# Block compression of a hybrid decoder step: contraction over tokens and half the features, pages loaded without transposes, products in runs of eight among the query tiles

**Trace summary.** The page is one execution under the profiler, slowest core; times in us unless marked ns, Lnnn a source line. Parts: engine busy times, 40 slices in busy tenths (PEclk is TensorE's granted clock), DMA queues, the critical chain, the costliest instruction groups (busy, mean ns, idle before and its releaser), DMA issues. The chain is left out here.

```text
span 2142.8 us, 35069 instructions
## 1 busy us (share of the span) xinstructions
PE 2039.9 (95%) x13618; PEld 1977.3 (92%) x13618; DVE 1069.5 (50%) x1589; ACT 876.5 (41%) x1280; POOL 104.1 (5%) x156
## 2 busy tenths in 40 slices
PE   6999999999899999999997999999999999999897
PEld 4998889889799999999995999999999999999895
DVE  4332345232466666465337555634455543455455
ACT  5332355332333444443335444432444432354443
POOL 0000030222000000000000000000000000000000
PEclk9998599999899999999998999999999999999997
DMA  7665653666555555576751555555555555555452
GB/s 212 178 172 151 165 160 92 175 168 199 167 139 139 150 137 140 155 203 179 199 144 52 148 147 156 140 153 141 155 148 145 156 138 156 143 153 150 118 141 86
DMA packets 535233, 324.02 MB, mean 151 GB/s; under 512 B 7841, under 2 KB 522322, under 8 KB 534392
## 3 DMA queue, kind: packets, MB, share of 16 engines
q1 hardware_dynamic: 518848, 272.12, 46.7%
q0 software_dynamic: 11024, 44.96, 6.7%
q10 hardware_dynamic: 5288, 5.93, 0.8%
HBM read 304.99 MB, written 22.04 MB: 153 GB/s over the span
## 5 line engine op out<-in xcount | busy, mean ns | idle before, releaser
L1008 DVE TENSOR_TENSOR wlo<-raw,whi 128x2048 fp32r<-128x2048 f32 x261 | 598.4, 2293 | 881.7 <-ACT whi L568 881.7
L1481 PE MATMUL ps<-hH,whi 128*128 128x320 f32 x2752 | 871.0, 316 | 13.3 <-issue 4.9
L1481 PE MATMUL ps<-hL,whi 128*128 128x320 f32 x2752 | 854.5, 311 | 0.0
L1481 PE MATMUL ps<-hH,wlo 128*128 128x320 f32 x2752 | 854.4, 310 | 0.0
L568 ACT ACTIVATE whi<-raw 128x2048 fp32r<-128x2048 f32 x261 | 499.3, 1913 | 732.1 <-PE ps L1481 625.5
L1481 PEld LDWEIGHTS ps<-hH,whi 128*128 128x128 f32 x2752 | 521.0, 189 | 27.2 <-issue 17.7
L1481 PEld LDWEIGHTS ps<-hL,whi 128*128 128x128 f32 x2752 | 521.4, 189 | 0.8
L1481 PEld LDWEIGHTS ps<-hH,wlo 128*128 128x128 f32 x2752 | 520.6, 189 | 0.0
L1481 PE MATMUL ps<-aH,whi 128*128 128x320 f32 x704 | 218.4, 310 | 2.6 <-DVE aL L1425 2.6
L1481 PE MATMUL ps<-aL,whi 128*128 128x320 f32 x704 | 217.9, 310 | 0.0
L1481 PE MATMUL ps<-aH,wlo 128*128 128x320 f32 x704 | 217.8, 309 | 0.0
(11 more groups left out here) (298 smaller groups left out, 1820.6 us busy)
## 6 DMA issues: line engine op xcount, KB each, us to landing
raw<-in_w_up SPq DMA_DIRECT2D x88, 1024.0 KB, 5.6
raw<-in_w_in SPq DMA_DIRECT2D x85, 1024.0 KB, 5.5
raw<-in_w_down SPq DMA_DIRECT2D x32, 1024.0 KB, 5.9
raw<-in_w_out SPq DMA_DIRECT2D x16, 1024.0 KB, 5.9
raw<-in_w_down SPq DMA_DIRECT2D x16, 768.0 KB, 5.0
raw<-in_w_branch_a SPq DMA_DIRECT2D x16, 512.0 KB, 4.0
raw<-in_w_branch_b SPq DMA_DIRECT2D x16, 512.0 KB, 5.3
merge_gates<-mgate ACTq DMA_DIRECT2D x32, 160.0 KB, 2.0
```

The costliest lines, as they stand in the source:

```text
L1008: TT(wlo[:, slot], raw[:, slot], whi[:, slot].bitcast(F32), ALU.subtract).then_inc(lo_ready, 1)
L1481: ins = pe.matmul(out, ww[:, slot, w, :], xx[:, k, :], start=(start and q == 0 and p_ == 0), stop=(stop and q == last and p_ == 2), skip_g ...
```

**Old kernel.**

| what | value |
|---|---|
| median of 3 runs | 2146.97 us (2143.66 to 2149.77) |
| profiled execution: time, span | 2144.27 us, 2142.8 us |
| TensorE busy, share of the span | 2039.9 us, 95% |
| weight loads (PEld) | 1977.3 us, 92% |
| VectorE / ScalarE / GpSimd | 50% / 41% / 5% |
| DMA | 324 MB, mean 151 GB/s |
| mean granted TensorE clock | 0.963 |

**Reference program.**

```python
D_MODEL, SEQ, DEC_BATCH, DEC_SEQ, PAST_LEN, PAGE_SIZE, NSA_BLOCK, NSA_HD = 2048, 256, 8, 8, 256, 128, 64, 128
def compress_blocks(kv, pe, w1, w2):            # kv (b, length, 2, G, HD), pe (64, 2, HD)
    kc = kv[:, :n_cmp * 64].reshape(b, n_cmp, 64, 2, G, HD)
    hid = silu(einsum('bnlcgd,lcde->bncge', kc + pe[:, :, None, :], w1))   # sum over token l and feature d
    out = einsum('bncge,cef->bncgf', hid, w2)
    return out[:, :, 0], out[:, :, 1]
def decoder_layer(x, past, ...):
    h = rmsnorm(x, ln1)
    (q_a, kvc, kvs, kvw, g_nsa, q_b, f_b, i_b, og_b, g_mrg) = split(h @ w_in)
    # prompt: kvc_full = kvc;  samples: kvc_full = concat(cache pages of kvc, kvc)
    o_a = nsa_mixer(...)      # compressed, selected and window branches, gated by sigmoid(g_nsa)
    o_hg = hgrn2(...)         # recurrent branch
    x1 = x + rmsnorm((sig(g_A) * (o_a @ w_a) + sig(g_B) * (o_hg @ w_b)) @ w_o)
    return x1 + rmsnorm(conv_ffn(rmsnorm(x1)))
```

**Modification.**

- The compression contracts over (token, half of the features): partition p holds token p % 64 and feature half p // 64. `blocks` is [128, c, group, 37, 64], where column 36 of a group holds `pe`. A product takes one feature index d of both halves: weights `w1[:, c, d]` and `w1[:, c, d+64]` on the two halves of the partitions, moving 73 columns (72 blocks and one for `pe`). There are 64 x 2 = 128 products. The `pe` column of the result is added as a bias in the silu (`hpe`).
- Cache pages go from memory straight to `blocks`: 4 DMAs from POOL's queue for each page (2 blocks x 2 feature halves, 64 KB each in runs of 256 B). The page transposes, their DVE additions and the copies of `pe4` are gone. The prompt's blocks come from `kvtok` by 8 DMAs; 2 more load `pe`.
- `w1` has four buffers of its own, 16 chunks of 512 KB (two DMAs of 64 partitions each, rows of 4 KB), in SP's queue between the weight loads. The eight compression tiles leave the ring and are no longer split.
- PE runs the products in runs: four runs of four in the gate tile, then two runs of eight in each of the first seven query tiles, after k = 3 and k = 11. The last query tile has none.
- The gate tile is moved between the 12 key/value and the 8 query tiles. Its low part lies in the same weights (columns 32 to 63), which makes 32 products in place of 48; a matrix `fold` adds the halves and turns them.
- The token transposes of key/value tile m-1 stand inside the gemm of tile m.
- `att_const` is loaded in three parts, one of them (`bias_s`) after the compression, since a `w1` buffer lies there.

```diff
-N_GATE = N_A
-N_CMP = N_GATE + 1
-N_MG = N_CMP + 8
+N_KV = 12
+N_GATE = N_KV
+N_MG = N_A + 1
+CHUNKS = 16
@@ SyncE
+            def w1_chunk(ch):
+                c, q = ch // 8, ch % 8
+                if ch >= 4:
+                    sp.wait_ge(w1_used, ch - 3)
+                for dh in range(2):
+                    sp.dma_start(w1_buf[ch % 4][HALF * dh:HALF * dh + HALF],
+                                 a["cmp_w1"][0, :, c, HALF * dh + 8 * q:HALF * dh + 8 * q + 8, :]
+                                 ).then_inc(w1_in[ch % 4], 16)
             load(N_GATE, N_GATE % 2, tile_src(w_in, slice(0, D), COL_GATE))
-            for c in range(2):
-                for q in range(4):
-                    n = N_CMP + 4 * c + q
-                    load(n, n % 2, a["cmp_w1"][0, 16 * q:16 * q + 16, c].rearrange("l d e -> d l e"), direct=True)
+            w1_chunk(0)
+            w1_chunk(1)
+            for q in range(8):
+                load(N_KV + 1 + q, (N_KV + 1 + q) % 2, tile_src(w_in, slice(0, D), q * P))
+                if q == 0:
+                    sp.wait_ge(tok_ps, 4)
+                if q < 7:
+                    w1_chunk(2 * q + 2)
+                    w1_chunk(2 * q + 3)
@@ GpSimd
+            def cmp_page(i, b, pg):
+                idx = po.value_load(ptab[0:1, ds(i, 1)], min_val=0, max_val=N_PHYS - 1)
+                for half in range(2):
+                    for dh in range(2):
+                        po.dma_start(by_half[HALF * dh:HALF * dh + HALF, ds(b + 1, 1), 2 * pg + half]...,
+                            cmp_pages[ds(idx, 1), :, half, :, HALF * dh:HALF * dh + HALF]...
+                            ).then_inc(blocks_in, 16)
+            with po.Fori(0, 2) as b:
+                for pg in range(2):
+                    cmp_page(b * 2 + pg, b, pg)
+            ...
+            for i in range(4, 16):
+                po.wait_ge(used, 1 + 2 * (i - 4) // 3)
+                cmp_page(i, i // 2, i % 2)
+            po.wait_ge(tok_ok, 4)
+            for b in range(NBLK):
+                for dh in range(2):
+                    ...   # prompt blocks from kvtok
@@ ScalarE
+            for m in range(N_KV):
+                evacuate(m, m)
+                if m < N_KV - 1:
+                    tokens(m)
+            ...
+            for m in range(N_KV, N_A):
+                evacuate(m, m + 1)
+                if m == N_KV + 2:
+                    hidden(0)
+                if m == N_KV + 6:
+                    hidden(1)
@@ TensorE
+            def inner(step):
+                ch, dd = step // 8, step % 8
+                c, d = ch // 8, step % HALF
+                if dd == 0:
+                    pe.wait_ge(w1_in[ch % 4], 32 * (ch // 4 + 1))
+                if step == 0:
+                    pe.wait_ge(blocks_in, 16 * (2 + 4 * 16 + 2 * NBLK))
+                ins = product(ps[:, 2 + c, 0:NCMP + 1], w1_buf[ch % 4][:, dd, :],
+                              blocks[:, c].rearrange("p g n d -> p d (g n)")[:, d, 0:NCMP + 1],
+                              start=(d == 0), stop=(d == HALF - 1))
+                if dd == 7:
+                    ins.then_inc(w1_used, 1)
+            for m in range(N_KV):
+                ...
+                    tile_part(m, m, 0, 8)
+                    tokens(m - 1)
+                    tile_part(m, m, 8, KT)
+            for q in range(4):
+                for k in range(4 * q, 4 * q + 4):
+                    for p_, xx in enumerate((hH, hL)):
+                        ins = product(ps[0:HALF, 4, 0:T], whi[:, N_GATE % 2, k, 0:HALF], xx[:, k, :], ...)
+                for i in range(4):
+                    inner(4 * q + i)
+            for q in range(8):
+                m, n = N_KV + q, N_KV + q + 1
+                pe.wait_ge(free[m % 2], m // 2)
+                for k in range(KT):
+                    tile_part(n, m, k, k + 1)
+                    if q < 7 and k in (3, 11):
+                        for i in range(8):
+                            inner(16 + 16 * q + (k // 8) * 8 + i)
+                    ...   # tokens(11), fold, pick, and in the last tile after k = 11 the products with w2
+            pe.wait_ge(tok_ok, N_KV)
+            pe.wait_ge(cc_ok, 2)
+            pe.wait_ge(gsel_ok, 1)
+            for par in range(2):
+                pe.wait_ge(free[par], N_A // 2)
```

More of the change, by code:

```diff
@@ L315, in layer @@
     ptab_in = S("ptab_in")
-    page_in = [S(f"page_in{i}") for i in range(4)]
-    pe_in, pe_ps, pe_ok, page_ps, page_ok = S("pe_in"), S("pe_ps"), S("pe_ok"), S("page_ps"), S("page_ok")
+    blocks_in, w1_used, bias_in = S("blocks_in"), S("w1_used"), S("bias_in")
+    w1_in = [S(f"w1_in{i}") for i in range(4)]
     hid_sg, hid_ok, cc_ps, cc_ok = S("hid_sg"), S("hid_ok"), S("cc_ps"), S("cc_ok")
@@ L443, in _ @@
             po.dma_start(w2[:], a["cmp_w2"][0].rearrange("c e f -> e c f")).then_inc(w2_in, 16)
[L444 to L459, removed]
+            for i in range(4, 16):
[3 more added lines that the diff above has]
+            for b in range(NBLK):
+                for dh in range(2):
+                    src = kvtok[BLK * (b % 2):BLK * (b % 2) + BLK, b // 2, 0:4 * P]
+                    po.dma_start(
+                        by_half[HALF * dh:HALF * dh + HALF, 0, b],
+                        src.rearrange("p (c d) -> p c d", c=4)[:, :, HALF * dh:HALF * dh + HALF]
+                        ).then_inc(blocks_in, 16)
+            po.dma_start(cat[:, 0:CA["bias_s"].start], a["att_const"][:, 0:CA["bias_s"].start]).then_inc(cat_in, 16)
+            po.dma_start(cat[:, CA["bias_s"].stop:], a["att_const"][:, CA["bias_s"].stop:]).then_inc(cat_in, 16)
             po.wait_ge(tok_ok, 12)
@@ L625, in _, with evacuate, tokens @@
             act.wait_ge(xt_out, 16)
-            def evacuate(n, u, i=None):
-                split_after(u, i, 4)
+            def evacuate(m, n):
+                split_after(n)
                 act.wait_ge(used, n + 1)
[L629 to L654, removed]
+                act.activation(kvq[:, m, :], ps[:, m % 2, 0:T], ACT.Copy).then_inc(free[m % 2], 1)
+            def tokens(f):
                 act.wait_ge(tok_ps, f + 1)
@@ L1079, in _ @@
                 c0 = (k % 2) * 24 + (k // 2) * 12
-                V.add(TT(gtmp[:, k, :], ps[:, 1, c0:c0 + 12], cat_["head"], ALU.mult))
+                V.add(TT(gtmp[:, k, :], ps[:, 6, c0:c0 + 12], cat_["head"], ALU.mult))
             V.sync()
             dve.tensor_reduce(gate_s[:], gtmp[:].rearrange("p k (h r) -> p k r h", r=3), X, ALU.add).then_inc(gsel_ok, 1)
+            for n in range(N_GATE + 1, N_A + 1):
+                split_after(n)
+                if n == N_GATE + 3:
+                    hidden(0)
+                if n == N_GATE + 7:
+                    hidden(1)
             dve.wait_ge(gsel_ok, 1)
@@ L1512, in _ @@
                     ins.then_inc(rsb_ps, 1)
-            pe.wait_ge(pe_in, 16)
             pe.wait_ge(par_ok, 1)
-            for c in range(2):
-                ins = pe.transpose(ps[:, 1, 384 + c * BLK:384 + c * BLK + BLK], pe_row[:, c, :], ident[0:BLK, 0:BLK])
-            ins.then_inc(pe_ps, 1)
             pe.wait_ge(rsb_ok, 1)
[L1521 to L1531, removed]
-                    gemm(n, n % 2, ps[:, n % 2, 0:T], hH, hL, all16)
@@ L1534, in turn @@
-            def turn(j):
-                for u in range(4):
-                    pe.wait_ge(free[u % 2], j * 2 + (1 + (u + 2) // 2))
-                    gemm(j * 4 + (4 + u), u % 2, ps[:, u % 2, 0:T], hH, hL, all16)
-                    pe.wait_ge(page_in[u], j * 16 + 16)
-                    if later(j):
-                        pe.wait_ge(page_ok, j * 4 + (u - 2))
-                    for c in range(4):
-                        ins = pe.transpose(ps[:, 4 + u, c * P:c * P + P], page[:, u, c * P:c * P + P], ident)
-                    ins.then_inc(page_ps, 1)
@@ L1546, in _ @@
-            turns(pe, N_A // 4 - 1, turn)
-            pe.wait_ge(lo_ready, N_GATE + 1)
-            for k in range(KT):
-                for p_, (ww, xx) in enumerate(((whi, hH), (whi, hL), (wlo, hH))):
-                    ins = product(ps[0:24, 2, 0:T], ww[:, N_GATE % 2, k, 0:24], xx[:, k, :],
-                                  start=(k == 0 and p_ == 0), stop=(k == 15 and p_ == 2))
-            ins.then_inc(used, 1)
-            pe.wait_ge(free[0], N_A // 2)
-            pe.wait_ge(free[1], N_A // 2)
@@ L1557, in _ @@
-            pe.wait_ge(page_ok, 17)
-            blocks = kcT[:].rearrange("p (c g) s (b l) -> p c l (g s b)", c=2, l=BLK)
-            for c in range(2):
-                for q in range(4):
-                    n = N_CMP + 4 * c + q
-                    pe.wait_ge(loaded[n % 2], n // 2 * 16 + 16)
-                    for l in range(16):
-                        ins = product(ps[:, c, 0:NCMP], raw[:, n % 2, l, :], blocks[:, c, 16 * q + l, :],
-                                      start=(q == 0 and l == 0), stop=(q == 3 and l == 15))
-                    ins.then_inc(used, 1)
-                    if n == N_CMP:
```

(18 more changed lines are left out.)

150 lines of the change are left out of this document (92 added, 58 removed).

**Predicted.** PE was taken as the bound, working nearly throughout, with a 76.4 us stretch mostly at half clock or idle. Terms from -76.4 to +28.9 us summed to -44.9, giving 2101 us from a median of 2147.0; range 2092 to 2121.

**After the run.** Change in run time: -1.8%.

The changed kernel takes 2106.3 us (median of 4 runs, 2101.1 to 2107.7) against 2145.3 us (4 runs, 2143.5 to 2149.8): a ratio of 0.9823, interval 0.9803 to 0.9842. 39.0 us were won. The sum of the forecast had named 44.9, its time was 2101 us and its range 2092 to 2121. The profiled execution took 2107.65 us.

A forecast was written before the change was run, and what follows sets the result against it.

The forecast's parts named there:

- The sum of the forecast: All PE work removed and added up to the first merge gate product: -44.9 us.
- The stretch from 195.3 to 271.7: Gate tile's end to first merge gate product: 76.4 us go, some 60 at half clock and 9 idle.
- The step: Compression runs among the gemms: clock stays at 1.00, since an idle time stood before the fall at 195.3.
- The second rival: Clock does not hold among the runs: 77 us lost, 2176 us; chance 0.03 whole, 0.06 in part.
- the third: Weight tiles late behind `w1` chunks, 1 to 2 us in each of seven tiles: 2107 to 2113 us; chance 0.05.
- The sign named for the clock: Granted clock 1.00 in every window from 45 to 220 us, at most a short fall behind the last query tile.
- I take 0.107: Time in us of each of 256 compression records at full clock: 27.4 us, range 25.6 to 37.6.
- Cost nothing: POOL's page loads: all issued at 109, landed at some 114, wanted by PE at 130 us, 16 us to spare.
- a part priced only by its transposes: Token transposes among the gemms, 12 x 3, 0.35 us each time: +4.2 us.
- The end: Behind the last query tile: PE waits 2.9 us for ACT, scores take 1.6: +4.5 us, and 1.5 for the clock.
- the first rival: A 256 B DMA piece costs 56 ns, twice one of 512 B; PE stalls 21 us: 2123 us; chance 0.08.
- 226.8: Forecast start in us of the first merge gate product, told as about 227 in place of 271.71.

The follow-up runs named there:

- one_block: Changed kernel with the last 112 compression products in one block in the first query tile, `w1` chunks 4 to 15 not loaded; 2106.1 us (one run).
- idle_block: Changed kernel, 112 compression products in one block ahead of the first query tile behind an idle wait, `w1` chunks 4 to 15 not loaded; 2133.1 us.
- before_fill_all: Kernel before plus 32 unused 320-column products at PE's wait ahead of the compression and 14 ahead of each following quarter; 2140.0 us, ratio 0.9976.
- cols37: Changed kernel with compression products moving 37 columns in place of 73, except at the first and last feature index; 2101.7 us.
- pages_paced: Changed kernel with page i loaded only after 1 + i // 2 tiles were used, none before some 48 us; 2107.5 us, ratio 0.9833 to before.
- copy_first: Changed kernel with ScalarE copying the last query tile and scaling q ahead of the split of tile 22; 2102.1 us, ratio 0.9804 to before.
- before_fill: Kernel before plus 32 unused 128x320 products where PE waits 4.44 us ahead of the compression; 2142.1 us, ratio 0.9983.
- paced_copy: Changed kernel with later, paced page loads and ScalarE's copy of the last query tile ahead of the split; 2103.9 us, ratio 0.9804 to before.

**Why the prediction was right, and by what it missed.**

- **Place and mechanism: right.** The stretch from 195.3 to 271.7 was the whole stake, and the end shifted with the first merge gate product: 1870.9 us behind it where 1871 had been named.
- **The clock: right, and now shown.** The step said that the idle time, not the small products, brought the clock down, and that products of 72 columns do not raise it. `one_block` and `idle_block` show both halves, and in the kernel before the clock fell inside the wait. It also follows that the interleaving is not what keeps the clock up while PE does not wait. The second rival did not come, and neither did the third: PE waited for nothing from 60 us to the end of the last query tile. The sign named for the clock, 1.00 in every window from 45 to 220, failed only at 54 to 58 us, behind the wait in tile 1.
- **What the clock alone is worth: not asked in the prediction.** The sum removed 76.4 us and put back what was left. `before_fill_all` gives a floor: 8.8 us came with the clock. For the rest there is an account, but no run that divides it: the loads no longer hold PE up, since 16 chunks are fetched beside query tiles with 320-column work, and the serial pieces are gone (the waits of 4.4 and 3.7 us, the page work).
- **The record's duration: the mis-sized term.** "I take 0.107", half of what it took at half clock. It measured 0.1206 in a run of eight and 0.114 in a run of four: 14 x 2.02 + 4 x 1.01 = 32.3 us in place of 28.9, 3.4 us too little. The range given for it, 0.10 to 0.147, held it. A duration taken at half clock is not to be halved. `cols37` shows that at full clock the moving columns count; why 0.2146 at half clock is less than twice 0.1206, and why a record takes longer in a longer run, stays open.
- **"Cost nothing" for the first pages: wrong.** The text priced POOL's instructions and the landing at 114 us, and the weights' share of the engines from 34 to 109 us on average. It did not look at 33 to 52 us alone, where the store of x, two weight tiles and five pages (19 of their DMAs) want the engines together. Tile 2 was issued at 36 and split at 51.9; PE waited 4.80 us, and 12 products behind it ran at 0.27 us (54.49 to 57.82), 1.6 us more. `pages_paced` takes the wait away. That it reached PE at all is owed to a part priced only by its transposes: the tokens of tile 0 stand inside the gemm of tile 1, and wait for a copy that stands behind a split on ACT.
- **The end: right.** From the last product to the first merge gate product 4.5 and 1.5 us were forecast, and 228.89 to 234.87 are 6.0, with the wait at 2.8 us and the scores at 3.0. `copy_first` confirms the cause.
- **Small pieces: the first rival is out.** 256 B cost 16.5 ns, near the end by bytes (14 ns), not 28 and not 56. The Trainium skill's read-modify-write below 512 B (DMA: Bandwidth & Descriptors, Specifications) costs nothing that is seen in these loads: 15.5 bytes a ns and engine, against 18 for POOL's pieces of 512 B.
- **The sum of the misses:** -0.7 (the first gemm began sooner), +4.8, +1.6, +3.4 and a remainder of -1.0 that is not traced make the 8.1 us between 226.8 and 234.87.

**What to carry to other kernels.**

Where PE drops to half clock, look for the wait ahead of the drop: the small products behind it may pay for it to their end, as 48 us of them did in `idle_block`. The length of the wait alone does not tell: 2.09 us went with a fall in `before_fill`, 2.40 us in `pages_paced` did not. To put wide products first behind a wait is what these rows suggest; no run here tried it. Then ask what would be late at full clock; here the loads were, and the changed kernel spreads them beside other work. An average share of the DMA engines hides a crowd: check it per load, in the microseconds in which the load is in flight.

**What the runs showed of the hardware.**

- A granted clock of 1.00 held through 28 us of float32 products with 73 columns; after an idle time of 5.27 us it was 0.50 for the next 48 us of the same products. It fell with a wait of 2.09 us in `before_fill`, and not with 2.40 us in `pages_paced`, 2.8 us in `paced_copy` and 0.92 us in `copy_first`.
- Behind a fall it was back after 3.3 to 3.4 us of 320-column products (54.49 to 57.82; 196.05 to 199.40). In the kernel before it read 0.50 from 263.2 to 268.6, through transposes with 128 columns, and 1.00 from 270.0, with no 320-column product between.
- A float32 record with 128x128 weights took 0.106 us with 37 columns and, with 73, 0.114, 0.1206, 0.125 and 0.126 in runs of 8, 16, 64 and 224 records. At half clock it took 0.213.
- A 1 MB load took 16 us to land, in place of the usual 5.5, while the store of x and the page DMAs ran beside it.
